# Two products for tiles 0 to 23 of the gate's last column part, and a sum carried to another bank

## The chip, the cores and the metric

The kernel is one program that runs on the 8 cores of one Trainium2 chip. Each core computes 64 of the 256 tokens for one half (2,048) of the 4,096 output columns and exchanges nothing with the others. The time is the device time of the slowest core in microseconds.

## The reference, cut to what matters

One attention layer with a per-layer embedding behind it. What the change touches is the last line: the gate, a product of the normalized x (256 x 4096) with `w_gate` (4096 x 4096).

```
def per_layer_embed(x, p_i, norm_g, w_gate, w_proj):
    gate = jax.nn.sigmoid((rms_norm(x, norm_g) @ w_gate).astype(jnp.float32))
    return x + (p_i @ w_proj) * gate.astype(x.dtype)

def reference(x, p, norm_g, ...):                 # DEPTH = 1
    h = rms_norm(x, norm_g[0])
    x = x + windowed_gqa(h, attn_w_in[0], attn_q_norm_g[0], attn_k_norm_g[0],
                         attn_sink[0], attn_w_out[0])
    return per_layer_embed(x, p[0], ple_norm_g[0], ple_w_gate[0], ple_w_proj[0])
```

## The kernel before

Every weight is read once from memory, in 456 units of 512 to 1,536 columns and 128 rows, in the order of the list `UNITS`: four phases of the input projections (with attention worked in between), the output projection, then the gate in three column parts. Part 0 of the gate takes 1,024 columns in 32 units of one tile of 128 rows each. Parts 1 and 2 take 512 columns each; a unit there holds two tiles side by side, and only the last eight tiles of part 2 (`LAST_SMALL = 8`) are single units of 512 columns. Part 2 is thus twelve double units, tiles 0 to 23, and eight single ones, tiles 24 to 31. It is the end of the program.

A unit goes through four engines, each working down the list in order. SyncE issues its transfer into the ring `raw_w` (11,264 columns), waiting for `lo_done` of the unit whose place it takes. ScalarE rounds it to the high half `w_hi` (line 416), in a ring of 5,120 columns that is free again when TensorE's `unit_done` says so. VectorE writes the low half `w_lo`, raw minus high (line 580). TensorE waits for `lo_done` and multiplies. The tokens are split in the same way: `x1S[:, k, 0]` is the high half of tile k with 64 columns, `x1S[:, k, 1]` the low one.

There are two ways to form the products. `both` (lines 760, 761) takes high and low tokens side by side as a stationary operand of 128 columns and multiplies the high and then the low weights: two products per tile. Rows 0 to 63 of the bank (`TOP`) then hold the high tokens' sum, rows 64 to 127 (`BOTTOM`) the low tokens' sum, and the two have to be added: ScalarE copies `BOTTOM` into `low` (`gate_low`, line 511) and VectorE adds `TOP` and `low` into `gs` (`gate_sum`, line 707). Parts 0 and 1 work so. Part 2 takes three products of 64 columns per tile (lines 845 to 847), all into `TOP` of bank 3, so that nothing has to be added at the end. Then ScalarE takes the sigmoid from the bank (line 573), and VectorE multiplies by `pj` and adds `x1` (lines 749, 753), in two halves of 256 columns.

The order of side work is written out by hand, by its place in the unit loop of each engine: what stands behind unit u's own instruction is done before unit u + 1. The copy-out, sum and sigmoid of part 1 stand behind the second, third and fifth unit of part 2. POOL multiplies and adds for parts 0 and 1 (lines 405, 407).

Of the kernel before, what the change touches and what calls it, by code (L numbers as in the profile page):

```python
# [55 lines left out]
ATT_A, ATT_B = 6, 7  # L56
PROJ_AT = 20
LAST_SMALL = 8
X1_AT = (1, 9, 9, 1)


# [55 lines left out]


UNITS, FIRST = make_units()


def ring(cols):

    at, after, held, start = [], [], [], 0
    for u, unit in enumerate(UNITS):
        if start + unit.cols > cols:
# [13 lines left out]


PIECES = {0: [(0, 0, N, 0), (1, 0, N, N)], 1: [(2, 0, N, 2 * N)],
          2: [(3, 0, N // 2, 3 * N), (3, N // 2, N, 3 * N + N // 2)]}


def encoder_layer(nc, xT, w_a, w_b, w_out, w_gate, w_proj, pT, g1T, g2T, q_gT, k_gT, sink, key_pos, own_pos, out):
    ctx = ExitStack()
    with ctx:
# [3 lines left out]
        def sem(name):  # L152
            return ctx.enter_context(nc.semaphore(name))
# [89 lines left out]
        g_low, g_sum, g_sig, g_mul, g_out = (sem("g_low"), sem("g_sum"), sem("g_sig"), sem("g_mul"), sem("g_out"))  # L243

        stored = sem("stored")

        def raw(u):
            return raw_w[:, RAW_AT[u]:RAW_AT[u] + UNITS[u].cols]
# [162 lines left out]
        def _(act):  # L411
# [101 lines left out]
            def gate_sigmoid(piece):  # L513
                n = PIECE_NO[piece]
                _, lo, hi_, col = piece
                act.wait_ge(r1_ready, 1)
                act.wait_ge(g_sum, n + 1)
                part = gs[:, col:col + hi_ - lo]
                nc.scalar.activation(part, part, ACT.Sigmoid, scale=r1).then_inc(g_sig, 1)
# [20 lines left out]
            for u, unit in enumerate(UNITS):  # L540
                if unit.kind == "a" and unit.part == 0:
                    token_hi(unit.kt)
                hi(u)
                if u % 2 == 0:
                    small_load(u // 2 - SMALL_AT // 2)
                if u == SMALL_USED:
                    act.wait_ge(vec_in, 64)
                    act.wait_ge(p_in, 16)
                    nc.scalar.activation(pS[:, :, 0, :], p_raw[:, :, :], ACT.Copy).then_inc(p_hi, 1)
                p, i = phase_of(u)  # L550
                if p is not None:
                    attention(p, i, u - i)
                for c, i in x1_parts_of(u):
                    x1_out(c, i)
                b = u - FIRST["proj", 0] - 6
                if 0 <= b < 4:
                    act.wait_ge(unit_done, FIRST["proj", 0] + 2 * PLE_T)
                    act.wait_ge(x1_ready, BLOCKS)
                    nc.scalar.activation(low[:, b, :], ps[BOTTOM, (6, 7, 4, 5)[b], :], ACT.Copy).then_inc(pj_low, 1)
                part, i = gate_part_of(u)  # L560
                if i == 1:
                    for k, piece in enumerate(PIECES[part]):
                        if part == 0 and k == 0:
                            act.wait_ge(pj_ready, 4)
                        gate_low(piece, u - i)
                elif i == 4:
                    for piece in PIECES[part]:
                        gate_sigmoid(piece)
            act.wait_ge(unit_done, len(UNITS))
            for piece in PIECES[2]:  # L570
                n = PIECE_NO[piece]
# [5 lines left out]
        def _(dve):  # L577
# [125 lines left out]
            def gate_sum(piece):  # L703
                n = PIECE_NO[piece]
                bank, lo_, hi_, col = piece
                dve.wait_ge(g_low, n + 1)
                nc.vector.tensor_tensor(gs[:, col:col + hi_ - lo_], ps[TOP, bank, lo_:hi_], low[:, n % 2, 0:hi_ - lo_], ALU.add)\
                  .then_inc(g_sum, 1)
# [7 lines left out]
            for u, unit in enumerate(UNITS):  # L716
                if unit.kind == "a" and unit.part == 0:
                    token_lo(unit.kt)
                lo(u)
                if u == SMALL_USED + 1:  # L720
                    dve.wait_ge(vec_in, 64)
                    nc.vector.tensor_scalar(nsink[:, :], nsink[:, :], -1.0, None, ALU.mult).then_inc(nsink_ready, 1)
                    dve.wait_ge(p_hi, 1)
                    nc.vector.tensor_tensor(pS[:, :, 1, :], p_raw[:, :, :], pS[:, :, 0, :].bitcast(F32), ALU.subtract)\
                      .then_inc(p_lo, 1)
                    distances()
                p, i = phase_of(u)
                if p is not None:
                    attention(p, i, u - i)
                for c, i in x1_parts_of(u):  # L730
                    x1_out(c, i)
                b = u - FIRST["proj", 0] - 7
                if 0 <= b < 4:
                    dve.wait_ge(pj_low, b + 1)
                    nc.vector.tensor_tensor(pj[:, b * N:(b + 1) * N], ps[TOP, (6, 7, 4, 5)[b], :], low[:, b, :], ALU.add)\
                      .then_inc(pj_ready, 1)
                part, i = gate_part_of(u)
                if i == 2:
                    for piece in PIECES[part]:
                        gate_sum(piece)  # L740

            for piece in PIECES[2]:
                n = PIECE_NO[piece]
# [13 lines left out]
        def _(pe):  # L757
# [16 lines left out]
            def flat(a):  # L774
                return a.rearrange("q s t -> q (s t)")
# [10 lines left out]
            def products(u, unit):  # L786
                kind, part, kt, sub = unit.kind, unit.part, unit.kt, unit.sub
                if kind == "a" and part == 0:
                    pe.wait_ge(x_lo, kt + 1)
                pe.wait_ge(lo_done, u + 1)  # L790
                if kind in "ab":
                    own = aT[:, kt, 0:2 * OWN]
                    if kind == "a":
                        keys_values(kt, u)
                        banks = ((2, 2 * KV_COLS),)
                    else:
                        banks = ((3, 0), (4, N), (5, 2 * N))
                    if kt == 0 and part:
                        pe.wait_ge(q_free if kind == "a" else z_free, part)
                    for bank, col in banks:  # L800
                        last = both(bank, own, u, col, kt == 0, kt == KT - 1)
                elif kind == "out":
                    if part == 0 and kt % HEADS == 0:
                        pe.wait_ge(go_split, kt // HEADS + 1)
                    if kt == 0:

                        if part == 0:
                            if sub:
                                pe.wait_ge(q_free, PHASES)
                            else:  # L810
                                pe.wait_ge(k0_free, PHASES)
                                pe.wait_ge(k1_free, PHASES)
                        elif sub == 0:
                            pe.wait_ge(z_free, PHASES)
                        else:
                            pe.wait_ge(go_ready, PHASES)
                    if kt == 8:
                        add_x(part, sub)
                    for b in range(2):
                        last = both(4 * part + 2 * sub + b, flat(goS[:, kt]), u, b * N, kt == 0, kt == KT - 1)  # L820
                elif kind == "proj":
                    if kt == 0:
                        pe.wait_ge(p_lo, 1)

                        pe.wait_ge(x1_ready, BLOCKS)
                        pe.wait_ge(x1_scaled, 4)
                    for b in range(2):
                        last = both((6, 4)[sub] + b, flat(pS[:, kt]), u, b * N, kt == 0, kt == PLE_T - 1)
                else:
                    if kt == 0:  # L830

                        pe.wait_ge(x1_ready, 4)
                        pe.wait_ge(x1_scaled, 2)
                    if part == 0 and kt % 8 == 0:
                        pe.wait_ge(x1_split, kt // 8 + 1)
                    for b in range(unit.cols // N):
                        if part == 0:
                            last = both(b, flat(x1S[:, kt]), u, b * N, kt == 0, kt == KT - 1)
                        elif part == 1:
                            last = both(2, flat(x1S[:, kt + b]), u, b * N, kt + b == 0, kt + b == KT - 1)  # L840
                        else:

                            where, k = ps[TOP, 3, :], kt + b
                            whi, wlo = split(w_hi, u, b * N, N), split(w_lo, u, b * N, N)
                            nc.tensor.matmul(where, x1S[:, k, 0, :], whi, start=k == 0, stop=False)  # L845
                            nc.tensor.matmul(where, x1S[:, k, 0, :], wlo, start=False, stop=False)  # L846
                            last = nc.tensor.matmul(where, x1S[:, k, 1, :], whi, start=False, stop=k == KT - 1)  # L847
                last.then_inc(unit_done, 1)

            def attention(p, i):  # L850
                if i == SUMS_OUT and p == 0:
# [149 lines left out]
```

## Time and profile before

| what | us |
|---|---|
| median of 3 runs | 861.01 (857.48 to 862.16) |
| the profiled execution, its time | 851.68 |
| its span on the slowest core, 6 | 849.9 |
| its shortest span, core 2 | 842.9 |

Busy shares of core 6: TensorE 87%, VectorE 84%, ScalarE 72%, POOL 31%; the DMA engines move 276 MB at a mean of 325 GB/s. The profiled execution is one run, and times inside the program are read from it, in microseconds from the start of the span. Products overlap in the records: a 128x512 product shows about 0.39 us, while the next one starts 0.23 us later.

### The profile page before, as it was taken

To read this page: it belongs to the slowest core of one execution; us is meant where nothing else is said; L and a number is where in the kernel's file an instruction comes from. 1 tells how busy PE (TensorE), PEld (TensorE's weight loads), DVE (VectorE), ACT (ScalarE), POOL (GpSimd) and SP (SyncE) were. 2 spreads that over 40 slices of the span, in tenths; PEclk is the share of its full clock that TensorE was granted. 3 is DMA by queue.
4 is the path that set the end of the run, shared out by engine and by line. 5 is a ranking of instruction groups with operands and counts; after the bars stand their busy time and mean duration, and the time that the engine had idled before them with its cause. 6 is when DMAs were issued, how large, how long until landed. Compare 5 with 4: busy or idle time off the path is not lost.

```text
span 849.9 us, 8532 instructions; the slowest of 8 cores (842.9 to 849.9 us)
## 1 busy us (share of the span) xinstructions
PE 737.6 (87%) x2886; PEld 538.0 (63%) x2886; DVE 715.3 (84%) x686; ACT 611.3 (72%) x693; POOL 261.9 (31%) x189
## 2 busy tenths in 40 slices
PE   4767888899999899999899999898787788777787
PEld 3445555588888688867678788675464455444444
DVE  6779999988887888988878888889788788888886
ACT  5556676787786777886776877877876688777765
POOL 3555999545031045041064031054120000010310
PEclk9999999988888888999988888789999999999999
DMA  8999999999999899999999999999999999999994
GB/s 270 314 298 328 319 338 327 329 340 344 338 329 345 295 322 342 327 334 347 317 342 339 334 342 331 333 333 330 338 324 341 323 343 328 335 329 331 336 318 162
DMA packets 71868, 276.07 MB, mean 325 GB/s; under 512 B 8784, under 2 KB 13264, under 8 KB 71824
## 3 DMA queue, kind: packets, MB, share of 16 engines
q1 hardware_dynamic: 70672, 275.28, 97.0%
q8 instruction: 23, 0.38, 0.3%
q10 hardware_dynamic: 1152, 0.24, 0.2%
q14 instruction: 21, 0.17, 0.1%
HBM read 274.97 MB, written 0.52 MB: 324 GB/s over the span
## 4 chain that ended last, share of the span: by engine, by line
DMA 43%; PE 30%; DVE 19%; ACT 6%; issue 1%; SPq 0%; ACTq 0%; DVEq 0%
DMA raw_w<-in_w_b 22%; DVE w_lo L580 16%; DMA raw_w<-in_w_out 14%; PE ps L760 8%; PE ps L761 8%; DMA raw_w<-in_w_gate 7%; ACT w_hi L416 5%; PE ps L770 4%; PE ps L771 4%; PE ps L772 4%; DVE aT L586 1%; PE ps L845 1%; DVE aT L584 1%; PE ps L847 1%; PE ps L846 1%
## 5 line engine op out<-in xcount | busy, mean ns | idle before, releaser
L580 DVE TENSOR_TENSOR w_lo<-raw_w,w_hi 128x1024 fp32r<-128x1024 f32 (+1 forms) x456 | 631.6, 1412 | 118.4 <-ACT w_hi L416 116.4
L416 ACT ACTIVATE w_hi<-raw_w 128x1024 fp32r<-128x1024 f32 (+1 forms) x456 | 529.9, 1170 | 217.8 <-DMA raw_w<-in_w_b 85.3
L760 PE MATMUL ps<-w_hi,aT 128*128 128x512 f32 x608 | 261.5, 430 | 36.0 <-DVE w_lo L580 28.8
L761 PE MATMUL ps<-w_lo,aT 128*128 128x512 f32 x608 | 251.4, 413 | 0.0
L760 PEld LDWEIGHTS ps<-w_hi,aT 128*128 128x128 f32 x608 | 123.3, 203 | 97.1 <-DVE w_lo L580 66.3
L760 PE MATMUL ps<-w_hi,goS 128*128 128x512 f32 x256 | 116.4, 455 | 34.4 <-DVE w_lo L580 31.7
L770 PE MATMUL ps<-w_hi,aT 128*128 128x512 f32 x256 | 110.7, 432 | 31.8 <-DVE w_lo L580 29.1
L761 PEld LDWEIGHTS ps<-w_lo,aT 128*128 128x128 f32 x608 | 123.8, 204 | 22.1
L772 PE MATMUL ps<-w_hi,aT 128*128 128x512 f32 x256 | 107.0, 418 | 0.0
L771 PE MATMUL ps<-w_lo,aT 128*128 128x512 f32 x256 | 106.7, 417 | 0.0
L761 PE MATMUL ps<-w_lo,goS 128*128 128x512 f32 x256 | 106.3, 415 | 0.0
L760 PEld LDWEIGHTS ps<-w_hi,goS 128*128 128x128 f32 x256 | 51.7, 202 | 78.0 <-DVE w_lo L580 66.6
L770 PEld LDWEIGHTS ps<-w_hi,aT 128*128 128x128 f32 x256 | 52.7, 206 | 56.4 <-issue 44.7
L772 PEld LDWEIGHTS ps<-w_hi,aT 128*128 128x128 f32 x256 | 52.8, 206 | 11.3
L771 PEld LDWEIGHTS ps<-w_lo,aT 128*128 128x128 f32 x256 | 52.9, 207 | 9.0
L761 PEld LDWEIGHTS ps<-w_lo,goS 128*128 128x128 f32 x256 | 52.3, 204 | 7.6
L344 POOL COPY xo<-S 128x64 f32<-128x64 f32 x32 | 38.2, 1193 | 41.0 <-DMA S<-in_xT 41.0
L351 POOL TENSOR_TENSOR over_P<-over_P 128x256 f32<-128x256 f32 x31 | 49.8, 1605 | 2.4
L386 POOL TENSOR_TENSOR zs<-zs,qs 128x512 f32<-128x512 f32 x4 | 5.2, 1290 | 140.2 <-ACT qs L476 140.2
L363 POOL TENSOR_TENSOR rstd<-ss,mhalf 128x8 f32<-128x8 f32 x4 | 9.1, 2274 | 114.7 <-DVE ss L632 114.7
L397 POOL TENSOR_TENSOR p_raw<-p_raw,mhalf 64x1 f32<-64x1 f32 x1 | 2.6, 2626 | 115.5 <-DVE p_raw L701 115.5
L394 POOL TENSOR_TENSOR goS<-kvs,goS 128x512 fp32r<-128x512 f32 x4 | 9.0, 2258 | 81.6 <-ACT goS L483 81.6
(123 smaller groups left out, 517.0 us busy)
## 6 DMA issues: line engine op xcount, KB each, us to landing
raw_w<-in_w_b SPq DMA_DIRECT2D x128, 768.0 KB, 11.8
raw_w<-in_w_a SPq DMA_DIRECT2D x128, 512.0 KB, 11.8
raw_w<-in_w_out SPq DMA_DIRECT2D x128, 512.0 KB, 14.5
raw_w<-in_w_gate SPq DMA_DIRECT2D x60, 512.0 KB, 15.1
S<-in_xT SPq DMA_DIRECT2D x32, 128.0 KB, 13.1
raw_w<-in_w_proj SPq DMA_DIRECT2D x4, 512.0 KB, 15.3
raw_w<-in_w_gate SPq DMA_DIRECT2D x8, 256.0 KB, 13.1
out<-over_aT SPq DMA_DIRECT2D x3, 128.0 KB, 11.5
```

The lines of the kernel that those rows point to most:

```text
L344: pool.tensor_copy(xo[:, kt, :], x_in_slot[:, 0:OWN]).then_inc(x_kept, 1)
L351: pool.tensor_tensor(sq_sum, sq_sum, x_sq[:, kt % 2, :], ALU.add).then_inc(own_squares, 1)
L363: pool.tensor_tensor(rstd[:, :], ss[:, :], mhalf[:, :], ALU.pow).then_inc(rstd_ready, 1)
L394: pool.tensor_tensor(goS[:, p * HEADS:(p + 1) * HEADS, 1, :], go.rearrange("q (h t) -> q h t", t=OWN), goS[:, p * HEADS:(p + 1) * HEADS, 0 ...
L416: nc.scalar.activation(split(w_hi, u), raw(u), ACT.Copy).then_inc(hi_done, 1)
L580: nc.vector.tensor_tensor(split(w_lo, u), raw(u), split(w_hi, u).bitcast(F32), ALU.subtract).then_inc(lo_done, 1)
L584: nc.vector.scalar_tensor_tensor(aT_rest[:, kt, :], x_st[:, kt % X_RING, :], g1[:, kt:kt + 1], aT_top[:, kt, :].bitcast(F32), ALU.mult, AL ...
L760: nc.tensor.matmul(ps[:, bank, :], stationary, split(w_hi, u, col, N), start=first, stop=False)
L761: return nc.tensor.matmul(ps[:, bank, :], stationary, split(w_lo, u, col, N), start=False, stop=last)
L770: nc.tensor.matmul(ps[:, t, :], top, whi, start=kt == 0, stop=False)
L771: nc.tensor.matmul(ps[:, t, :], top, wlo, start=False, stop=False)
L772: nc.tensor.matmul(ps[:, t, :], rest, whi, start=False, stop=kt == KT - 1)
```

## The change

For the tiles below `EARLY_KT = 24` part 2 uses `both` into bank 3, two products per tile. The last eight tiles keep three products, into `TOP` of bank 4, which the sigmoid reads now. The early tiles' sum is brought there in three steps. `EARLY_END` is the number of units ahead of the first single one. ScalarE, behind the high half of the second single unit, waits until the early tiles are multiplied and copies `BOTTOM` of bank 3 out. VectorE, behind the low half of the third single unit, adds `TOP` and the copy into `gs`. TensorE, behind the fifth single unit, multiplies that sum by the 64x64 unit matrix, in plain f32, accumulating into bank 4. The three late products are also put in another order.

```
-          2: [(3, 0, N // 2, 3 * N), (3, N // 2, N, 3 * N + N // 2)]}
+          2: [(4, 0, N // 2, 3 * N), (4, N // 2, N, 3 * N + N // 2)]}
...
+EARLY_END = FIRST["gate", 2] + EARLY_KT // 2
...                                                          # ScalarE
+                if u == EARLY_END + 1:
+                    act.wait_ge(unit_done, EARLY_END)
+                    act.wait_ge(g_sum, 2)
+                    nc.scalar.activation(low[:, 1, :], ps[BOTTOM, 3, :], ACT.Copy).then_inc(early_low, 1)
...                                                          # VectorE
+                if u == EARLY_END + 2:
+                    dve.wait_ge(early_low, 1)
+                    nc.vector.tensor_tensor(gs[:, 3 * N:4 * N], ps[TOP, 3, :], low[:, 1, :], ALU.add).then_inc(early_sum, 1)
...                                                          # TensorE
+                        elif kt + b < EARLY_KT:
+                            last = both(3, flat(x1S[:, kt + b]), u, b * N, kt + b == 0, kt + b == EARLY_KT - 1)
                         else:
-                            where, k = ps[TOP, 3, :], kt + b
+                            where, k = ps[TOP, 4, :], kt + b
+                            if k == EARLY_KT:
+                                pe.wait_ge(pj_ready, 4)
...
+                if u == EARLY_END + 4:
+                    pe.wait_ge(early_sum, 1)
+                    nc.tensor.matmul(ps[TOP, 4, :], ident[0:OWN, 0:OWN], gs[:, 3 * N:4 * N], start=False, stop=False)
```

ScalarE's queue around the single units, before. The rows are high halves of 512 columns, one for each of the eight units, of which the first five stand here:

```order
L416 ACTIVATE w_hi<-raw_w 128x512 [waits unit_done,raw_in13]
L416 ACTIVATE w_hi<-raw_w 128x512 [waits unit_done,raw_in14]
L416 ACTIVATE w_hi<-raw_w 128x512 [waits unit_done,raw_in0]
L416 ACTIVATE w_hi<-raw_w 128x512 [waits unit_done,raw_in1]
L416 ACTIVATE w_hi<-raw_w 128x512 [waits unit_done,raw_in2]
```

And the same place of the changed kernel (line 419 is the high half, line 575 the copy out of bank 3):

```order
L419 ACTIVATE w_hi<-raw_w 128x512 [waits unit_done,raw_in13]
L419 ACTIVATE w_hi<-raw_w 128x512 [waits unit_done,raw_in14]
L575 ACTIVATE over_aT<-ps 64x512 [waits g_sum,unit_done]
L419 ACTIVATE w_hi<-raw_w 128x512 [waits unit_done,raw_in0]
L419 ACTIVATE w_hi<-raw_w 128x512 [waits unit_done,raw_in1]
```

The copy stands between the second and the third single unit, and six high halves are queued behind it.

VectorE, the changed kernel, from the last double units to the end of the list (line 587 is the low half, line 750 the addition):

```order
L587 TENSOR_TENSOR w_lo<-raw_w,w_hi 128x1024 [waits hi_done] x9
L587 TENSOR_TENSOR w_lo<-raw_w,w_hi 128x512 [waits hi_done] x3
L750 TENSOR_TENSOR over_aT<-ps,over_aT 64x512 [waits early_low]
L587 TENSOR_TENSOR w_lo<-raw_w,w_hi 128x512 [waits hi_done] x5
L759 TENSOR_TENSOR over_aT<-over_aT 64x256 [waits g_sig,g_out]
```

Before, the eight low halves of 512 columns stood in one piece; now the addition stands behind the third.

TensorE, the changed kernel, from the last double unit's products to the unit matrix (lines 770, 771 are `both`, 859 to 861 the three products, 865 the unit matrix):

```order
L770 MATMUL ps<-w_hi,aT 128x512
L771 MATMUL ps<-w_lo,aT 128x512
L859 MATMUL ps<-w_hi,aT 64x512 [waits pj_ready,lo_done]
L860 MATMUL ps<-w_hi,aT 64x512
L861 MATMUL ps<-w_lo,aT 64x512
...
L859 MATMUL ps<-w_hi,aT 64x512 [waits lo_done]
L860 MATMUL ps<-w_hi,aT 64x512
L861 MATMUL ps<-w_lo,aT 64x512
L865 MATMUL ps<-over_aT,ident 64x512 [waits early_sum]
L859 MATMUL ps<-w_hi,aT 64x512 [waits lo_done]
```

Before, all 32 tiles of this part were groups of three; now 24 are groups of two, and one more product stands behind the fifth of the last eight.

## Rows read from the trace of the kernel before

**Rows 1.** The page's first line.
```profile
span 849.9 us, 8532 instructions; the slowest of 8 cores (842.9 to 849.9 us)
```
**Rows 2.** The page: DMA busy tenths in 40 slices, and the chain's shares by engine.
```profile
DMA  8999999999999899999999999999999999999994
...
DMA 43%; PE 30%; DVE 19%; ACT 6%; issue 1%; SPq 0%; ACTq 0%; DVEq 0%
```
**Rows 3.** Chain that ended last, core 6, from 811 us: start us, us, what.
```profile
811.67 14.44 DMA raw_w<-in_w_gate
...
827.22 3.70 DVE w_lo L580 x2
...
830.97 0.44 PE ps L845
...
845.10 0.48 ACT over_aT L573
```
**Rows 4.** The same chain on core 2, where it reaches TensorE.
```profile
830.99 0.44 PE ps L845
```
**Rows 5.** Timeline of ScalarE: start us, us, engine, line; high halves of single units 2, 3 and 8.
```profile
836.92 0.62 ACT L416 ACTIVATE w_hi<-raw_w 128x512 fp32r<-128x512 f32 x1
837.44 0.62 ACT L416 ACTIVATE w_hi<-raw_w 128x512 fp32r<-128x512 f32 x1
840.62 0.64 ACT L416 ACTIVATE w_hi<-raw_w 128x512 fp32r<-128x512 f32 x1
```
**Rows 6.** Timeline of VectorE: the last double unit, then the third and last single ones.
```profile
836.53 1.22 DVE L580 TENSOR_TENSOR w_lo<-raw_w,w_hi 128x1024 fp32r<-128x1024 f32 x1
838.87 1.29 DVE L580 TENSOR_TENSOR w_lo<-raw_w,w_hi 128x512 fp32r<-128x512 f32 x2
841.89 0.68 DVE L580 TENSOR_TENSOR w_lo<-raw_w,w_hi 128x512 fp32r<-128x512 f32 x1
```
**Rows 7.** Timeline of TensorE: first and last product of the double unit, then the end.
```profile
838.00 0.39 PE L845 MATMUL ps<-w_hi,aT 128*64 128x512 f32 x1
...
839.16 0.39 PE L847 MATMUL ps<-w_hi,aT 128*64 128x512 f32 x1
839.39 0.39 PE L845 MATMUL ps<-w_hi,aT 128*64 128x512 f32 x1
...
844.68 0.39 PE L847 MATMUL ps<-w_hi,aT 128*64 128x512 f32 x1
```
**Rows 8.** Timeline: prices of like instructions, on TensorE, ScalarE and VectorE.
```profile
700.04 1.96 PE L783 MATMUL ps<-ident,xo 128*64 128x128 f32 x16
701.93 0.50 PE L760 MATMUL ps<-w_hi,goS 128*128 128x512 f32 x1
...
819.73 0.58 ACT L511 ACTIVATE over_aT<-ps 64x512 f32<-64x512 f32 x1
820.21 1.04 ACT L416 ACTIVATE w_hi<-raw_w 128x1024 fp32r<-128x1024 f32 x1
...
796.92 1.27 DVE L707 TENSOR_TENSOR over_aT<-ps,over_aT 64x512 f32<-64x512 f32 x2
```
**Rows 9.** Windows: busy us by engine, granted clock, DMA share, GB/s; then timeline rows.
```profile
792.00:800.00 8.00, 5.37 (x19) 3.22 (x20) 6.81 (x8) 6.85 (x10) 0.44 (x1) 1.00 1.01 332
800.00:808.00 8.00, 5.59 (x17) 3.15 (x16) 7.45 (x5) 5.90 (x7) 7.84 (x4) 0.83 0.99 331
818.00:845.00 27.00, 24.65 (x100) 12.90 (x100) 21.26 (x21) 17.33 (x22) 3.86 (x2) 1.00 0.75 247
...
805.82 0.63 PE L760 MATMUL ps<-w_hi,aT 128*128 128x512 f32 x1
806.25 0.63 PE L761 MATMUL ps<-w_lo,aT 128*128 128x512 f32 x1
807.08 2.29 DVE L580 TENSOR_TENSOR w_lo<-raw_w,w_hi 128x1024 fp32r<-128x1024 f32 x1
827.68 2.15 POOL L407 TENSOR_TENSOR over_aT<-over_aT 64x512 f32<-64x512 f32 x1
```

More of the change, by code:

```diff
@@ L58 @@
 LAST_SMALL = 8
+EARLY_KT = 24
 X1_AT = (1, 9, 9, 1)
@@ L245, in encoder_layer @@
         stored = sem("stored")
+        early_low, early_sum = sem("early_low"), sem("early_sum")
         def raw(u):
@@ L840, in products @@
                             last = both(2, flat(x1S[:, kt + b]), u, b * N, kt + b == 0, kt + b == KT - 1)
-                        else:
-                            where, k = ps[TOP, 3, :], kt + b
+                        elif kt + b < EARLY_KT:
+                            last = both(3, flat(x1S[:, kt + b]), u, b * N, kt + b == 0, kt + b == EARLY_KT - 1)
+                        else:
+                            where, k = ps[TOP, 4, :], kt + b
+                            if k == EARLY_KT:
+                                pe.wait_ge(pj_ready, 4)
                             whi, wlo = split(w_hi, u, b * N, N), split(w_lo, u, b * N, N)
-                            nc.tensor.matmul(where, x1S[:, k, 0, :], whi, start=k == 0, stop=False)
-                            nc.tensor.matmul(where, x1S[:, k, 0, :], wlo, start=False, stop=False)
-                            last = nc.tensor.matmul(where, x1S[:, k, 1, :], whi, start=False, stop=k == KT - 1)
+                            nc.tensor.matmul(where, x1S[:, k, 0, :], whi, start=k == EARLY_KT, stop=False)
+                            nc.tensor.matmul(where, x1S[:, k, 1, :], whi, start=False, stop=False)
+                            last = nc.tensor.matmul(where, x1S[:, k, 0, :], wlo, start=False, stop=k == KT - 1)
                 last.then_inc(unit_done, 1)
+                if u == EARLY_END + 4:
+                    pe.wait_ge(early_sum, 1)
+                    nc.tensor.matmul(ps[TOP, 4, :], ident[0:OWN, 0:OWN], gs[:, 3 * N:4 * N], start=False, stop=False)
             def attention(p, i):
```

## The prediction, made before the changed kernel was run

> **What bounds the kernel now.** I read the spans first, then the shares, then the chain of waits, and at last the end of the run instruction by instruction. The slowest core spans 849.9 us [rows 1]. The DMA line of the page stands at nine tenths or more of all 16 engines in every slice but the first and the last, and the chain of waits that ended last is DMA first (43%) [rows 2]: nearly the whole run is paced by weights arriving, and work taken off TensorE there is worth nothing. So the only place where the edited products can matter is where the chain leaves the DMA for good. On core 6 it goes from the transfer of 811.67 through the split of a double unit (until 830.93) to TensorE at 830.97, and stays on TensorE until ScalarE takes the sigmoid at 845.10 [rows 3]. Core 2, the shortest one (842.9 us), ends the same way, on TensorE from 830.99 [rows 1, 4].
>
> I call the twelve double units of the last column part D0 to D11 (tiles 0 to 23) and the eight single ones S0 to S7 (tiles 24 to 31). What matters is how far TensorE lags behind VectorE, which writes its low halves. D11's low half ends at 836.53 + 1.22 = 837.75 and TensorE starts D11 at 838.00, only 0.25 late; S7's low half ends at 841.89 + 0.68 = 842.57 and TensorE ends at 844.68 + 0.23 = 844.91 (products start 0.23 apart) [rows 6, 7]. If TensorE had no lag, the end would be 842.57 + 0.05 + 3 x 0.23 = 843.31. So 1.6 us is all that fewer products could give, and nearly all of that lag is built up in S0 to S7, where a unit needs 0.69 us of TensorE but only 0.60 of VectorE. The change leaves exactly these at three products.
>
> **Part 1, 24 fewer products.** Worth 24 x 0.23 = 5.5 us of TensorE time, but in D0 to D10 TensorE then only waits more for low halves, whose times the transfers set. What reaches the end is D11: it starts when its low half is there, 837.75 + 0.05 = 837.80, instead of 838.00 (0.20), and needs 4 x 0.23 = 0.92 instead of 1.38 (0.46). D11 ends at 838.72 instead of 839.39 [rows 7]. **Gain: 0.67 us.** The stationary operand grows from 64 to 128 columns; the loads ran beside the products in both forms in the trace, so I price that at nothing. If it didn't hide, each would cost the difference between the two loads, under 0.1 us on D11.
>
> **Part 2, the product with the unit matrix.** It sits on TensorE between S4 and S5, 64x512 in plain f32, and the trace has no such product. The nearest row is line 783, the same kind with 128 columns: 16 records, which are 8 products as the code issues them, with 128 columns each, from 700.04 to the next product at 701.93, so 1.89 us for 1,024 columns or **0.95 us** for 512 [rows 8]. From below, two records at the 0.23 of a single-pass product would be 0.46. I take 0.95, since its row has the same type. TensorE is by then the engine that ends last, so all of it is on the path. TensorE alone thus stands at 838.72 + 24 x 0.23 + 0.95 = 845.19 against 844.91: the product costs more than part 1 gives, before any wait is counted.
>
> **Part 3, the wait on ScalarE.** After the high half of S1 ScalarE waits until D11's products are done, and the high halves of S2 to S7 are queued behind that wait; VectorE needs them for the low halves and TensorE needs those. In the profile ScalarE begins S2's high half at 837.44 [rows 5], which is before D11's low half is even finished (837.75), so the wait cannot be empty. From the end of a product's 0.23 to ScalarE it takes 845.10 - 844.68 - 0.23 = 0.19 [rows 3, 7], so the copy out of the bank starts at 838.72 + 0.19 = 838.91. The next instruction behind such a copy starts 0.48 later (819.73, 820.21) [rows 8]: S2's high half starts at 839.39 instead of 837.44, **1.95 us late**. It takes 0.62 and ends at 840.01; the low half follows 0.03 later and ends at 840.72, against 838.87 + 0.68 = 839.55 before [rows 6]. All later weights have landed by 840.62, when S7's high half began [rows 5], and high halves then follow each other at 0.52, so ScalarE holds up nothing further.
>
> **Part 4, the addition on VectorE.** It starts 0.60 after S2's low half did, at 840.64 (the copy ended at 838.91 + 0.58 = 839.49, long before), and costs 0.60 of VectorE's queue: two additions of that shape take 1.27, one 0.68 [rows 8]. S3's low half starts at 841.24 and ends at 841.92. TensorE has done S2 by 840.77 + 0.69 = 841.46 and starts S3 at 841.97.
>
> **The sum.** From there TensorE has S3 to S7, 15 products at 0.23 = 3.45, and the unit matrix, 0.95; the low halves, 0.60 apart, come faster than its 0.69 a unit, and the sum for the unit matrix is ready at 840.64 + 0.68 = 841.32. The end is 841.97 + 3.45 + 0.95 = 846.37 against 844.91: **+1.5 us** (gain 0.67, product 0.95, lost to the two inserted waits 1.18). After that nothing changes: the sigmoid and the products by VectorE read bank 4 as they read bank 3. The profiled execution took 851.68 us, 1.8 more than its span, so its counterpart is 853.2. The median of the runs shown is 861.01 (857.48 to 862.16), 9.3 above the profiled execution; a shift at the tail adds to either, which makes **862.5 us**.
>
> **Bounds.** With the unit matrix at 0.46 the sum is +1.0. If the waits behind ScalarE and VectorE cost nothing and the unit matrix 0.46, it is 838.72 + 5.52 + 0.46 = 844.70, or -0.2. With the unit matrix at the rate of half clock (twice 0.95) it is +2.4. So without a change of clock the change is worth -0.2 to +2.4.
>
> **Rivals.** *It pays as TensorE time.* If TensorE's lag had been the whole story the end would move to the limit of 843.31, -1.6 us, 859.4. For it: the chain of waits is TensorE without a break for 14 us. Against it: D11 starts only 0.25 after its low half, so little of the lag comes from the tiles that are edited, and the unit matrix takes back 0.95.
>
> *The clock falls.* With two products per tile TensorE works 0.92 us per double unit. In 792 to 800 that same density ran at 1.00; in 800 to 808, where a low half took up to 2.29 us instead of 1.22 while POOL was working, the granted clock was 0.83 on average, with products 0.43 apart, the 1.2 GHz level instead of 2.4 [rows 9]. In the last part POOL works once more, at 827.68, and before, with three products per tile, the clock was 1.00 from 818 to 845 [rows 9]. That sparse stretch now holds 0.92 instead of 1.38 us of products for each such low half. A fall that ends before D10 costs nothing, since TensorE catches up. One that covers D11 costs 4 x 0.20 = 0.8, and up to 1.6 with D10: +2.3 to +3.1, 863.3 to 864.1. The Trainium skill ("TensorE: Matmul & The Clock Gate", section "What's actually happening") says that the array runs at the full clock only while it has been busy and falls back to half when it has been idle, which speaks against thinning out products that nobody waits for. The fall at 800 to 808 after gaps agrees with it.
>
> *The clock is low through the end.* This is the case on the other side: if the half level held for S3 to S7 and the unit matrix, 15 products cost 0.20 more each and the unit matrix 0.95 more, +4.0 on top of +1.5, so +5.5 and 866.5. It decides from about +4.3, when some three quarters of the tail's products run at half clock. Against it: there TensorE has no gap over 0.7 us, and the clock was 1.00 from 818 to 845 [rows 9].
>
> *It doesn't do what it says.* The program's order shows the edited products and the three new instructions in place, so I give it almost nothing: 861.0.
>
> **How the numbers follow.** +0.5 to +2.4 as summed: 0.66. Between -0.2 and +0.5: 0.12. Clock falls over D10 and D11: 0.12. Clock low to the end: 0.05. Pays: 0.03. No effect: 0.02. A measurement of this kernel can tell about 0.5%, 4.3 us, from no change; all cases but one lie within it, and the runs scatter by some 2 us around a median. The range is the bounds and the clock over D11 (-0.2 to +3.1) widened by that scatter: 859.0 to 866.0. Faster 0.04, same 0.87, slower 0.09.
>
> **What would show it.** In the changed kernel's profile: ScalarE idle for about 1.4 us before the copy of bank 3, released by TensorE; S2's low half some 1.2 us later relative to D11's than before; two records of the unit matrix that together hold TensorE 0.9 us; TensorE waiting for low halves in D0 to D11 and again before S2 and S3; the end of the last product 1.5 us later relative to the last landing. It is wrong if TensorE's copy-out starts before D11 is done, if the unit matrix takes under 0.5 us, or if the granted clock after tile 12 is under 1.00.

## The result and the profile after

| what | before | changed |
|---|---|---|
| median, us (20 runs each) | 858.66 | 861.07 |
| lowest and highest | 855.46, 864.38 | 859.02, 865.25 |
| profiled execution, us | 851.68 | 859.02 |
| its spans, slowest and fastest core | 849.9, 842.9 | 857.2, 850.4 |

The ratio is 1.0032 with a 95% interval of 1.002 to 1.0044, which is 2.7 us slower (1.7 to 3.8); the two medians stand 2.4 apart. On another chip (the last run below) it was 1.0019, 1.0004 to 1.0033. The two profiled executions differ by 7.3 us, and 5.5 of it already stand at the end of D11's low half (837.75 and 843.25 on their slowest cores): that is when the weights land, which varies from run to run, so their times can't be subtracted. I compare them from a common event at the end: the **tail**, which runs from the end of D11's low half to the end of the last product (its start plus 0.23). What stands behind the last product takes 4.94 to 4.99 us on every core of both.

First the page of the changed kernel, the lines that answer to [rows 1, 2] (DMA busy tenths, chain by engine):

```profile
span 857.2 us, 8492 instructions; the slowest of 8 cores (850.4 to 857.2 us)
...
DMA  8999999999999999999999999999999999999993
...
DMA 44%; PE 28%; DVE 21%; ACT 5%; issue 1%; SPq 0%; ACTq 0%; DVEq 0%
```

Nothing has moved there: the weights pace the run to the last slice. The timeline of ScalarE on its slowest core, 1, answers to [rows 5] (line 419 the high halves, 575 the copy, 580 the sigmoid):

```profile
841.90 1.14 ACT L419 ACTIVATE w_hi<-raw_w 128x512 fp32r<-128x512 f32 x2
844.54 0.59 ACT L575 ACTIVATE over_aT<-ps 64x512 f32<-64x512 f32 x1 [1.50 <-PE ps L771]
845.04 3.22 ACT L419 ACTIVATE w_hi<-raw_w 128x512 fp32r<-128x512 f32 x6
852.47 0.83 ACT L580 ACTIVATE over_aT<-ps,p_raw 64x256 f32<-64x256 f32 x2 [4.21 <-PE ps L861]
```

ScalarE has done the high halves of S0 and S1, stands for 1.50 us until TensorE releases it, copies, and only then does the six that are left, without a pause. VectorE, against [rows 6] (line 587 the low halves, 750 the addition):

```profile
842.03 1.23 DVE L587 TENSOR_TENSOR w_lo<-raw_w,w_hi 128x1024 fp32r<-128x1024 f32 x1 [0.48 <-ACT w_hi L419]
...
845.69 0.69 DVE L587 TENSOR_TENSOR w_lo<-raw_w,w_hi 128x512 fp32r<-128x512 f32 x1 [1.23 <-ACT w_hi L419]
846.30 0.68 DVE L750 TENSOR_TENSOR over_aT<-ps,over_aT 64x512 f32<-64x512 f32 x1
846.90 3.08 DVE L587 TENSOR_TENSOR w_lo<-raw_w,w_hi 128x512 fp32r<-128x512 f32 x5
```

D11's low half ends at 842.03 + 1.22 = 843.25, S2's at 846.38, so 3.13 later, where before it was 1.80 on [rows 6] (837.75 to 839.55). The addition stands between S2 and S3. TensorE, against [rows 7]:

```profile
843.31 0.50 PE L770 MATMUL ps<-w_hi,aT 128*128 128x512 f32 x1 [0.51 <-DVE w_lo L587]
843.65 0.39 PE L771 MATMUL ps<-w_lo,aT 128*128 128x512 f32 x1
843.88 0.40 PE L770 MATMUL ps<-w_hi,aT 128*128 128x512 f32 x1
844.11 0.39 PE L771 MATMUL ps<-w_lo,aT 128*128 128x512 f32 x1
...
846.43 0.45 PE L859 MATMUL ps<-w_hi,aT 128*64 128x512 f32 x1 [0.55 <-DVE w_lo L587]
...
847.63 0.45 PE L859 MATMUL ps<-w_hi,aT 128*64 128x512 f32 x1 [0.28 <-DVE w_lo L587]
847.91 0.40 PE L860 MATMUL ps<-w_hi,aT 128*64 128x512 f32 x1
...
848.83 0.40 PE L861 MATMUL ps<-w_lo,aT 128*64 128x512 f32 x1
849.15 1.07 PE L865 MATMUL ps<-over_aT,ident 64*64 64x512 f32 x2
850.15 0.44 PE L859 MATMUL ps<-w_hi,aT 128*64 128x512 f32 x1
...
852.04 0.40 PE L861 MATMUL ps<-w_lo,aT 128*64 128x512 f32 x1
```

TensorE now waits for VectorE at D11, at S2 (0.55) and at S3 (0.28), where before it ran without a gap from 830.97 on [rows 3]. The unit matrix takes two records and pushes the next product from 848.83 + 0.23 = 849.06 to 850.15: 1.09 us. The last product ends at 852.27, the tail is 852.27 - 843.25 = 9.02. Before it was 844.91 - 837.75 = 7.16 on core 6, and 7.00 to 7.16 on all eight; in the changed kernel it is 9.01 to 9.05 on seven cores. **The tail is 2.0 us longer** (9.02 against a median of 7.02 over the cores before), which lies inside both intervals.

The eighth core, 6, has 9.83. Its timeline of TensorE around D11, and the stretch with the granted clock (columns: busy us of the engines, then clock, DMA share, GB/s):

```profile
839.63 0.63 PE L770 MATMUL ps<-w_hi,aT 128*128 128x512 f32 x1
840.06 0.63 PE L771 MATMUL ps<-w_lo,aT 128*128 128x512 f32 x1
840.49 0.59 PE L770 MATMUL ps<-w_hi,aT 128*128 128x512 f32 x1
840.91 0.40 PE L771 MATMUL ps<-w_lo,aT 128*128 128x512 f32 x1
841.15 0.40 PE L770 MATMUL ps<-w_hi,aT 128*128 128x512 f32 x1
...
837.40:841.00 3.60, 3.60 (x10) 2.70 (x10) 3.51 (x4) 2.10 (x3) 0.00 (x0) 0.53 0.56 214
```

The first two rows are D10's last products, the other three are D11's. D10's stand 0.43 apart, the 1.2 GHz level, while D11 is due (its low half ended at 839.75). D11 starts at 840.49, 0.74 behind its low half instead of 0.05, and its products are 0.24 apart again from the second on. The copy could start only 2.07 after the low half instead of 1.29, and everything behind it is as late.

### The profile page after: what moved, and what is told of

The parts are those of the page before. It is cut to its first block, busy times and chain, and to the rows that moved or that the text cites. A ratio compares the mean times of both kernels' runs of the same rounds, so it can differ in the third digit from the quotient of the medians.

```text
span 857.2 us, 8492 instructions; the slowest of 8 cores (850.4 to 857.2 us)
## 1 busy us (share of the span) xinstructions
PE 745.8 (87%) x2864; PEld 546.1 (64%) x2864; DVE 718.6 (84%) x687; ACT 611.6 (71%) x694; POOL 235.0 (27%) x189
## 4 chain that ended last, share of the span: by engine, by line
DMA 44%; PE 28%; DVE 21%; ACT 5%; issue 1%; SPq 0%; ACTq 0%; DVEq 0%
DMA raw_w<-in_w_b 22%; DVE w_lo L587 17%; DMA raw_w<-in_w_out 13%; DMA raw_w<-in_w_gate 9%; PE ps L770 8%; PE ps L771 7%; ACT w_hi L419 5%; PE ps L780 3%; PE ps L782 3%; PE ps L781 3%; DVE aT L591 1%; DVE qs L616 0%; DVE aT L593 0%; PE ps L901 0%; DVE zs L621 0%
## 5 line engine op out<-in xcount | busy, mean ns | idle before, releaser
L770 PE MATMUL ps<-w_hi,aT 128*128 128x512 f32 x632 | 276.8, 438 | 34.7 <-DVE w_lo L587 27.8
L771 PE MATMUL ps<-w_lo,aT 128*128 128x512 f32 x632 | 266.2, 421 | 0.0
L770 PEld LDWEIGHTS ps<-w_hi,aT 128*128 128x128 f32 x632 | 131.2, 208 | 99.6 <-DVE w_lo L587 68.1
L771 PEld LDWEIGHTS ps<-w_lo,aT 128*128 128x128 f32 x632 | 131.8, 209 | 23.3
L780 PE MATMUL ps<-w_hi,aT 128*128 128x512 f32 x256 | 112.7, 440 | 29.8 <-DVE w_lo L587 26.8
L782 PE MATMUL ps<-w_hi,aT 128*128 128x512 f32 x256 | 109.1, 426 | 0.0
L781 PE MATMUL ps<-w_lo,aT 128*128 128x512 f32 x256 | 108.9, 425 | 0.0
L780 PEld LDWEIGHTS ps<-w_hi,aT 128*128 128x128 f32 x256 | 54.2, 212 | 54.2 <-issue 42.6
L782 PEld LDWEIGHTS ps<-w_hi,aT 128*128 128x128 f32 x256 | 54.3, 212 | 11.4
L781 PEld LDWEIGHTS ps<-w_lo,aT 128*128 128x128 f32 x256 | 54.4, 212 | 9.3
L378 POOL TENSOR_SCALAR S<-dist,slopes 128x256 f32<-128x256 f32 x16 | 32.5, 2044 | 0.0
```

What stands on the lines that cost most here:

```text
L378: last = pool.tensor_scalar(S[:, j, :], dist[:, :], slopes[:, p * PAIRS + j:p * PAIRS + j + 1], None, ALU.mult)
L770: nc.tensor.matmul(ps[:, bank, :], stationary, split(w_hi, u, col, N), start=first, stop=False)
L771: return nc.tensor.matmul(ps[:, bank, :], stationary, split(w_lo, u, col, N), start=False, stop=last)
L780: nc.tensor.matmul(ps[:, t, :], top, whi, start=kt == 0, stop=False)
L781: nc.tensor.matmul(ps[:, t, :], top, wlo, start=False, stop=False)
L782: nc.tensor.matmul(ps[:, t, :], rest, whi, start=False, stop=kt == KT - 1)
```

## The experiments

All variants are timed beside runs of the kernel before on the same chip. One chip had the first four, another the last four.

**e1: the changed kernel without the unit matrix.**

```
-                if u == EARLY_END + 4:
-                    pe.wait_ge(early_sum, 1)
-                    nc.tensor.matmul(ps[TOP, 4, :], ident[0:OWN, 0:OWN], gs[:, 3 * N:4 * N], start=False, stop=False)
```

> The changed kernel without the product with the unit matrix; the early tiles' sum is formed but never reaches bank 4, so the last 512 columns' gate lacks tiles 0 to 23. The measure is the tail, from the end of D11's low half to the end of the last product: 7.00 to 7.16 us on every core before, 9.01 to 9.05 after on seven cores of eight. My theory (three inserted steps, each with its own price on the path): the tail shortens by what TensorE shows between S4 and S5, 1.10, to 7.9, and the kernel stays about 0.9 us slower than before. Rival, the clock (thinner work on TensorE brings falls to the half level that cost time in the tail): the tail stays near 9.0. Rival, VectorE's queue is the limit there: the last low half ends at 6.73, so the tail would shorten only as far as 7.5 and no further.

Measured: a tail of 7.87 to 7.90 on all eight cores, ratio 0.9997 (0.9978 to 1.0015). The last low half ends at 6.73 as in the changed kernel. On core 0 D11's low half ends at 845.55, and these are TensorE's first product of D11 and its last product:

```profile
845.60 0.50 PE L770 MATMUL ps<-w_hi,aT 128*128 128x512 f32 x1
...
853.19 0.40 PE L861 MATMUL ps<-w_lo,aT 128*64 128x512 f32 x1
```

853.19 + 0.23 - 845.55 = 7.87. The unit matrix is 1.14 us of the tail, all of it on the path, and VectorE isn't the limit. Taking it out does not bring the 7.0 back. The 0.9 us by which e1 should still be slower than before can't be seen in the ratio, whose interval is -1.9 to +1.3 us.

**e2: the same steps, later places**, of the copy, the addition and the unit matrix in turn.

```
-                if u == EARLY_END + 1:
+                if u == EARLY_END + 4:
...
-                if u == EARLY_END + 2:
+                if u == EARLY_END + 5:
...
-                if u == EARLY_END + 4:
+                if u == EARLY_END + 6:
```

> The changed kernel with all three steps kept and only their places moved: the copy behind the high half of S4, the addition behind the low half of S5, the unit matrix behind S6. ScalarE then reaches the copy after D11 is done and waits for nothing. My theory: S2's low half ends 1.8 after D11's, as before (3.1 in the changed kernel), TensorE runs from D11 to the end without a gap, and the tail is 1.1 + 24 x 0.23 + 1.1 = 7.7, so 0.7 us slower than before and 1.3 faster than the changed kernel. Rival, the places don't matter and the loss is added work alone: the tail stays at 9.0. Rival, the intended gain appears once the waits are gone: a tail under 7.0.

Measured: a tail of 7.73 to 7.76 on six cores, 7.87 and 8.05 on two where S0's weights landed late, so that the copy began 2.2 and 2.4 behind D11's low half instead of 1.4; ratio 0.9996 (0.9983 to 1.0009). ScalarE's timeline on core 7:

```profile
845.05 3.85 ACT L419 ACTIVATE w_hi<-raw_w 128x1024 fp32r<-128x1024 f32 x6 [0.21 <-DMA raw_w<-in_w_gate]
848.81 0.58 ACT L575 ACTIVATE over_aT<-ps 64x512 f32<-64x512 f32 x1
849.29 1.66 ACT L419 ACTIVATE w_hi<-raw_w 128x512 fp32r<-128x512 f32 x3
```

No wait stands before the copy, and the same three steps cost 1.3 us less. What they still cost is TensorE's: 7.74 is 0.7 over before, the unit matrix less what the products give. By the time alone, e2 and before can't be told apart.

**e3: the split at tile 4.**

```
-EARLY_KT = 24
+EARLY_KT = 4
```

> The changed kernel with the split at tile 4 instead of 24: two products for tiles 0 to 3, three for the other 28, and the three steps behind D3, D4 and D6, where TensorE waits for weights anyway. My theory: all three steps are hidden, the tail is 7.0 to 7.2 and the time is that of before within 0.2%. Rival, the added instructions cost wherever they stand: a tail or a time 1 to 2 us longer than before. Rival, TensorE time is worth something in the paced stretch: then with only 4 of 24 products saved and 1.1 added the time would be over that of before by about 0.2 to 0.9.

Measured: ratio 1.0000 (0.9981 to 1.0019), but tails of 7.00, 7.21, 7.41, 7.63, 7.74, 7.80, 7.87 and 8.14. My expectation of 7.0 to 7.2 held on one core and a hair over on another. S0 to S7's low halves come as before (the last at 4.82), so the extra is TensorE's lag at D11. The tail of 8.14 is core 5's, where D11's low half ends at 844.72; its first product and the last one of all:

```profile
845.96 0.40 PE L859 MATMUL ps<-w_hi,aT 128*64 128x512 f32 x1
...
852.63 0.40 PE L861 MATMUL ps<-w_lo,aT 128*64 128x512 f32 x1
```

With three products TensorE has 1.38 us of work in a double unit that comes every 1.1 to 2.1 us, and the 1.10 of the unit matrix at D6 is carried along. From D6's low half to D11's 6.91 us pass on core 5, no more than the 5 x 1.38 of its products, and D11 starts 1.23 late. On core 2 8.24 pass, and D11 starts 0.06 late (tail 7.00). On average half of the 1.10 still stands five units later (mean tail 7.60). "It waits for weights there anyway" was too generous a word for that stretch. The rival that added work costs 1 to 2 us wherever it stands is refuted by the size on seven of the eight cores. The other rival named 0.2 to 0.9 us, and the tails' mean lies 0.6 over before: added TensorE time does cost something here. The ratio's interval, -1.6 to +1.6 us, can't decide it.

**e4: a third product back in tiles 0 to 21, into a bank nobody reads.**

```
                         elif kt + b < EARLY_KT:
+                            if kt == 0 and b == 0:
+                                pe.wait_ge(pj_ready, 4)
+                            if kt < 22:
+                                nc.tensor.matmul(ps[:, 5, :], flat(x1S[:, kt + b]), split(w_lo, u, b * N, N), start=True, stop=True)
```

> The changed kernel with a third 128x512 product back in tiles 0 to 21, into bank 5, which nobody reads; tiles 22 and 23 (D11) keep two. TensorE's density up to D10 is that of before. In the changed kernel's profile the granted clock fell to half at 829 to 841 us on five cores of eight, and on none of them before; only on core 6 did the fall reach D11, with a tail of 9.83. Theory of the clock as a side cost: no fall after 818 on any core, a tail of 9.0 to 9.1 on all eight, and a median a few tenths of a us lower than the changed kernel's. Rival, the clock makes the main part of the loss: a tail and a time near those of before (7.0). Rival, the third product keeps TensorE behind its low halves so that D11 starts late: up to 0.25 more, 9.3.

Measured: tails of 9.01 to 9.25, ratio 1.0011 (0.9995 to 1.0026), and no core's granted clock below 1.00 from D0 to the last product. The loss is there without the falls, so the clock is not its main part. On the six cores where the tail is over 9.05 TensorE started D11 0.26 to 0.42 behind its low half, without a pause behind the third products of D10, as the last rival said.

**e5: two products in all 32 tiles, copy and addition at the very end, no second bank.** From the kernel before:

```
+                        elif part == 2:
+                            last = both(3, flat(x1S[:, kt + b]), u, b * N, kt + b == 0, kt + b == KT - 1)
...
             for piece in PIECES[2]:
-                n = PIECE_NO[piece]
-                bank, lo, hi_, col = piece
-                nc.scalar.activation(gs[:, col:col + hi_ - lo], ps[TOP, bank, lo:hi_], ACT.Sigmoid, scale=r1).then_inc(g_sig, 1)
+                gate_low(piece, len(UNITS))
+            for piece in PIECES[2]:
+                gate_sigmoid(piece)
...
+            for piece in PIECES[2]:
+                gate_sum(piece)
             for piece in PIECES[2]:
```

> The kernel before with two products per tile in all 32 tiles of the last part, into bank 3, and the copy, the addition and the sigmoid at the very end, in two halves of 256 columns; no second bank, no unit matrix. Theory: TensorE then needs 0.46 us for a single unit and is bound by VectorE's low halves, so the tail (from D11's low half to the last product) is 4.82 + 0.05 + 0.57 = 5.4 instead of 7.0 to 7.2; the copy and the addition of the first half, about 0.4 each and 0.1 of waits, lengthen what follows the last product from 4.97 to 5.9. From D11's low half to the end of the span 11.3 instead of 12.0 to 12.1: 0.7 us faster than before. Rival, the chain behind the last product costs more than the tail gives: 12.0 or more.

Measured: ratio **0.9982 (0.9968 to 0.9997)**, 853.96 against 855.21: the only version whose interval lies below 1 (e7's median is lower, but its gate leaves tiles out and its interval reaches over 1). From D11's low half to the end of the span it takes 11.40 to 11.44 on five cores (11.3 was expected) and up to 11.95 on the others, against 11.95 to 12.13 before and 13.96 to 14.04 on seven cores of the changed kernel. The end on core 1, TensorE, then ScalarE, then VectorE:

```profile
846.78 0.50 PE L762 MATMUL ps<-w_hi,aT 128*128 128x512 f32 x1
847.11 0.40 PE L763 MATMUL ps<-w_lo,aT 128*128 128x512 f32 x1
...
847.60 0.65 ACT L511 ACTIVATE over_aT<-ps 64x256 f32<-64x256 f32 x2 [2.21 <-PE ps L763]
848.52 0.91 ACT L519 ACTIVATE over_aT<-over_aT,p_raw 64x256 f32<-64x256 f32 x2 [0.27 <-DVE over_aT L707]
...
848.01 0.75 DVE L707 TENSOR_TENSOR over_aT<-ps,over_aT 64x256 f32<-64x256 f32 x2 [1.29 <-ACT over_aT L511]
849.13 0.42 DVE L751 TENSOR_TENSOR over_aT<-over_aT 64x256 f32<-64x256 f32 x1 [0.37 <-ACT over_aT L519]
```

TensorE is done 0.62 after the last low half (tail 5.43 to 5.45 on six cores). The copy of the first half starts at 847.60, its addition at 848.01, its sigmoid at 848.52: 0.92 us between the start of the copy and that of the sigmoid, which before stood in the copy's place. All that stands behind the last product takes 5.96 to 6.01 on seven cores, 1.0 more than before. That is paid out of the 1.6 that the tail gives, and 0.6 is left; the 1.5 us of the ratio hold that with their interval of 0.3 to 2.7.

**e6: copy only** (the changed kernel without the addition and the unit matrix) and **e7: products only** (without the copy as well). Both leave out the addition and the unit matrix (the latter as in e1), e7 the copy too:

```
-                if u == EARLY_END + 2:
-                    dve.wait_ge(early_low, 1)
-                    nc.vector.tensor_tensor(gs[:, 3 * N:4 * N], ps[TOP, 3, :], low[:, 1, :], ALU.add).then_inc(early_sum, 1)
...
-                if u == EARLY_END + 1:
-                    act.wait_ge(unit_done, EARLY_END)
-                    act.wait_ge(g_sum, 2)
-                    nc.scalar.activation(low[:, 1, :], ps[BOTTOM, 3, :], ACT.Copy).then_inc(early_low, 1)
```

> The changed kernel with the copy on ScalarE in its place, without the addition and the unit matrix; the last 512 columns' gate lacks tiles 0 to 23. Theory: S2's low half ends 3.13 after D11's as in the changed kernel, S3's follows 0.60 later instead of 1.2, TensorE runs from S2 on without a gap: a tail of 3.18 + 0.06 + 18 x 0.23 = 7.4. The copy and its wait then cost 0.8 against the products alone, the addition 0.5 and the unit matrix 1.10. Rival, the addition costs nothing since TensorE is behind anyway: the tail stays at the 7.88 of the run without the unit matrix.

> The changed kernel with only its products: two for tiles 0 to 23, three for the rest, none of the three steps; the last 512 columns' gate lacks tiles 0 to 23. Theory: nothing but D11's two products less reaches the end, a tail of 1.09 + 24 x 0.23 = 6.6 instead of 7.0 to 7.2, 0.4 to 0.5 us faster than before. Rival, TensorE time in the paced stretch is worth something: 24 x 0.23 = 5.5 us, or a good part of it, faster than before. Rival, the falls of the clock that thinner work brings take more than the 0.4: no faster, or slower, than before.

Measured: e6 has a tail of 7.36 to 7.40 on seven cores (8.26 on one, where a fall of the clock covers D11), ratio 0.9992 (0.9972 to 1.0012). On core 5, where D11's low half ends at 835.69, VectorE's low halves of S2 to S7 follow each other without the addition, and TensorE ends at 842.85 + 0.23 = 843.08, 7.39 later:

```profile
838.12 3.70 DVE L587 TENSOR_TENSOR w_lo<-raw_w,w_hi 128x512 fp32r<-128x512 f32 x6 [1.22 <-ACT w_hi L419]
...
842.85 0.39 PE L858 MATMUL ps<-w_lo,aT 128*64 128x512 f32 x1
```

e7 has 6.60 to 6.62 on all eight, ratio 0.9984 (0.9965 to 1.0004). The last row of e7's TensorE on core 7 and VectorE's on the way there:

```profile
836.80 7.25 DVE L583 TENSOR_TENSOR w_lo<-raw_w,w_hi 128x1024 fp32r<-128x1024 f32 x10 [0.29 <-ACT w_hi L419]
837.89 4.86 ACT L419 ACTIVATE w_hi<-raw_w 128x512 fp32r<-128x512 f32 x8
...
845.62 0.39 PE L854 MATMUL ps<-w_lo,aT 128*64 128x512 f32 x1
```

ScalarE and VectorE run their single units without a stop (D11's low half ends at 839.24), and TensorE ends at 845.85, 6.61 later. The 24 dropped products, 5.5 us of TensorE time, are worth 0.4 to 0.55 us of tail. The new order of the three late products costs and gives nothing: from the first product of S0 to the end of the last of S7 it is 5.52 in e7 as before.

The tail can't show what the dropped products give ahead of D11's low half. The ratio allows -3.0 to +0.3 us for the whole, which excludes the 5.5 but not a part of it. What ScalarE's high halves waited for in the kernel before says more (core 6, 818 to 850: us in total, times, longest):

```profile
ACT w_hi L416 <- DMA raw_w<-in_w_gate: 6.1, 11, 1.1
```

The view has no row in which they wait for TensorE. From D0 to D11 that holds on seven of the eight cores; on core 7 one wait of 0.81 us is put down to TensorE. So the rest of the 5.5 us lengthens TensorE's waits, as far as that trace shows.

**e8: the changed kernel again**, on the second chip.

> The changed kernel itself, on the chip and beside the runs of before that the variants share. Theory: a tail of 9.0 and up to 9.8 where a fall of the clock covers D11, a ratio to before of 1.002 to 1.004. Rival, a part of the first measurement's 2.7 us was the chip and its clock: a ratio of 1.000 to 1.002 here.

Measured: 1.0019 (1.0004 to 1.0033), tails of 9.02 to 9.06 on seven cores and 9.63 on one with a fall at D11. The tail is the same to 0.05 us on both chips; the two ratios overlap in 1.002 to 1.0033. Whether the first chip's 2.7 us hold more than the tail's 2.0 these runs can't tell.

**The tail, part by part**, by the typical core of each profile:

| kernel | tail, us | step |
|---|---|---|
| before | 7.02 | |
| products only (e7) | 6.60 | -0.42 |
| with the copy (e6) | 7.39 | +0.79 |
| with the addition (e1) | 7.88 | +0.49 |
| with the unit matrix (changed) | 9.02 | +1.14 |
| changed, later places (e2) | 7.74 | -1.28 |

**The clock.** Two products for most of the part: before D11 and around it the granted clock fell to half for 3.4 us on 24 of 56 cores (the changed kernel twice, e1, e2, e5, e6 and e7). Three products (before, e3, e4): on none of 24. The fall came mostly 8 to 3 us ahead of the end of D11's low half, where it costs nothing; on three cores it lasted into D11 and its tail was 0.6 to 0.9 longer. In the profile of the changed kernel, core 1, around such a harmless one:

```profile
818.00:830.00 12.00, 10.83 (x39) 6.34 (x38) 11.24 (x12) 9.12 (x10) 0.00 (x0) 1.00 1.00 326
830.00:836.00 6.00, 3.61 (x13) 2.02 (x13) 4.27 (x4) 3.58 (x5) 4.02 (x2) 1.00 1.01 294
836.00:839.50 3.50, 3.50 (x10) 2.72 (x10) 2.54 (x3) 2.39 (x3) 0.00 (x0) 0.51 0.93 319
839.50:852.00 12.50, 11.04 (x41) 5.54 (x40) 8.68 (x12) 6.60 (x11) 0.00 (x0) 1.00 0.23 87
```

It follows the stretch of 830 to 836, where POOL works for 4.02 us and TensorE's records cover only 3.61 of 6 us. But POOL's two instructions stand there on every core of every version, with a fall or without, so what decides on which cores it falls is open. e4's 0 of 8 cores is thin evidence alone, as on its chip e1 and e2 had falls on 5 of 16; the 0 of 24 against 24 of 56 carry it.

## Why the prediction was right where it was, and what it missed

The forecast was no change that 0.5% could show, with a shift of +1.5 us; it came out at +0.3%, +2.7 us by the ratio and +2.0 in the tail. That 862.5 was forecast and 861.07 measured is in part luck: the forecast started from 861.01, the median of three runs, which is 2.4 above the 858.66 of twenty, and its shift was 0.5 to 1.2 too small. The inserted steps were rightly seen as what the change costs, and where, but several sizes and one of its own signs were missed:

- **What bounds the kernel.** Right as far as the runs show: the 5.5 us of products are not gained (e7), as the chain's shares and the start of D11 0.25 behind its low half had said. The DMA line of [rows 2] was misread in one slice: the 14th stands at eight tenths too, which changes nothing at the end. And the reverse doesn't hold: e3 shows that work put onto TensorE five double units before D11 does arrive in part.
- **Part 1, the 24 products: -0.67.** The size missed: -0.42 by e7. The step took core 6, where D11 had started 0.20 later than it had to; on four of the eight it started 0.05 or 0.06 behind its low half already and there was nothing to gain but two products. And it priced D11 at 4 x 0.23 from the moment of its start, but the first product behind a wait takes longer to pass: 843.31 to 843.65, 0.34. The trace of before had shown it, on core 6 and in the form with two products:

```profile
792.19 0.49 PE L760 MATMUL ps<-w_hi,aT 128*128 128x512 f32 x1 [0.26 <-DVE w_lo L580]
792.53 0.39 PE L761 MATMUL ps<-w_lo,aT 128*128 128x512 f32 x1
```

- **Part 2, the unit matrix: +0.95.** All on the path, as forecast, but 1.09 in the rows and 1.14 by e1. The row of line 783 gave the rate of a running series; here 0.09 pass before the first of the two records, the two hold 1.00 (849.15 to 850.15), and the product behind them takes 0.28.
- **Part 3, ScalarE's wait, and part 4, the addition: +1.18.** Right to 0.1: 0.79 and 0.49 by e6 and e1, together 1.28. The high half of S2 began 1.79 after D11's low half; the forecast had 839.39 - 837.75 = 1.64. Of the 0.15, 0.12 are again D11's first product behind its wait and its start.
- **The sum.** The tail was forecast at 846.37 - 837.75 = 8.62 and came out at 9.02. Of these 0.40, 0.11 are the first product of D11 behind its wait, 0.05 each those of S3 and behind the unit matrix, and 0.14 the unit matrix; the rest is hundredths. I had priced every product at the 0.23 of a running series. The other 0.14 between +1.46 and +2.0 is core 6 itself, whose tail before was 7.16 where the typical core has 7.02.
- **The clock as a rival.** The last sign that the prediction named against itself came true: the granted clock after tile 12 was under 1.00 on five of the eight cores. It does not carry the loss: falls came on 24 of 56 cores but lasted into D11 on three, and e4, without a fall, has the tail of 9.0 to 9.25 all the same. The price was met by luck. The prediction had 0.8 as four products of D11 at the half level; the 0.81 of core 6 are mostly D10's products, which were late and let D11 start at 0.74, though D10 and D11 together had been priced at 1.6. The same density in 792 to 800 of [rows 9] ran at the full clock, and 32 of the 56 cores had no fall, so two products a tile do not bring one each time. The Trainium skill ("TensorE: Matmul & The Clock Gate", section "What's actually happening") says that a monitor sets the array's clock by how busy it has been recently. The counts agree with it: falls on 24 of 56 cores with fewer products, on none of 24 with all of them.
- **"It pays as TensorE time"** is refuted: e7 shows what the products alone give.

## What to carry to other kernels

Before taking work off the engine that the chain of waits shows last, ask how late that engine is at each point behind the one that feeds it: only the lag that the cut work itself builds up can be won, and here that was 0.4 us of 5.5. A step that has to be ordered into another engine's queue should stand where its input is ready when the queue arrives; the same three steps cost 1.3 us less two to three units later. And where a correction has to be added once, adding it in the tail behind the last product (1.0 us) was cheaper than a third product for every tile (1.6, of which 0.4 come from the double units and 1.2 from the eight single ones), so try the plain form to the end before splitting it.

## What the runs showed of the hardware that was not expected

- A plain f32 product of 64x512 with the unit matrix is recorded as two products that push the next product back by 1.08 to 1.10 us, on all 40 cores of the five profiles that have it, nearly five times the 0.23 of a product in a series.
- The first product behind a wait takes 0.34 to the next one with a 128-column operand (843.31 to 843.65) and 0.28 with 64 columns (847.63 to 847.91), against 0.23 in a series.
- With a third product whose result nobody reads the clock stayed at its full level on all eight cores of one execution, where the same kernel without it had falls on five and on four. It bought no time here, since the falls mostly cost none.
- Where TensorE has caught up before D11 and no weights land late, the tail repeats to 0.05 us between cores, executions and chips, while whole executions differ by some us; differences of 0.5 us that no median of a dozen runs resolves can be read from it. Where TensorE is late for D11 the tail is longer by that lag: 7.00 to 7.16 before, 7.00 to 8.14 in e3.
